# A hybrid decoder step on one core: the experts' units put into one stream, with a seventh place for pieces

## The chip, the cores and the metric

The kernel runs on one core of a Trainium2 chip. Its time is the device time of one execution in microseconds. Three runs of the kernel before took 1849.35, 1850.91 and 1858.44 us; the median is 1850.91 us.

## The reference

One step of a two-layer decoder trunk over 256 prompt tokens and 8 sample tokens, 264 in all, in float32 with a model width of 1024. The first layer is a gated DeltaNet mixer with a dense SwiGLU; the second is a gated MLP mixer with a mixture of eight SwiGLU experts, of which each token uses two. Both layers attend to 256 memory tokens. The change lies in the mixture of experts, in the steps just ahead of it and in the last layer norm:

```python
def swiglu(x, w_gu, w_down):
    F = w_down.shape[-2]
    gu = x @ w_gu
    return (jax.nn.silu(gu[..., :F]) * gu[..., F:]) @ w_down

def moe_swiglu(x, w_router, w_gu, w_down):
    logits = jnp.einsum('btd,de->bte', x, w_router).astype(jnp.float32)
    top_val, top_idx = lax.top_k(logits, TOP_K)
    gates = jax.nn.softmax(top_val, axis=-1)
    ...
    for e in range(N_EXP):
        y = y + combine[..., e:e + 1] * swiglu(x, w_gu[e], w_down[e])
    return y

x = layer_norm(ALPHA * x + h, ln1_g[i], ln1_b[i])
f = moe_swiglu(x, moe_router[j], moe_w_gu[j], moe_w_down[j])
x = layer_norm(ALPHA * x + f, ln2_g[i], ln2_b[i])
```

D_FF is 3584, so one expert has 44 MB of weights, and all eight are read.

## The kernel before

Each engine has its own program, and semaphores order the work between them. The mixture computes every expert for a tile of up to 128 of its tokens.

**Units.** The weights of one expert are cut into 42 units of 128 x 2048 numbers (1 MB), in the order of ORDER (line 266): for each chunk c of 512 hidden columns (seven of them, c = 0 to 6) gate, up, gate, up, and behind these four the two down units of chunk c - 1. The last two units of an expert are the down units of chunk 6, with no gate or up unit ahead of them. I write g00 for the first gate unit of chunk 0, u61 for the second up unit of chunk 6, d60 and d61 for the last two down units.

**A unit's way.** SyncE issues the load of a unit into one of six places (`half_slots`; `expert_unit` of SyncE), once the unit that had the place six units before is split. ScalarE copies the place into `split_w[.., 0, ..]`, rounded to the shorter float format of TensorE (`unit_hi`), once TensorE has used the unit three before, since there are three such buffers. VectorE writes the remainder into `split_w[.., 1, ..]` (`unit_lo`). TensorE then runs 12 matmuls of 128 x 512 (`expert`, line 2384, through the helper of line 1780). With the matmuls of a chunk's gate and up done, ScalarE computes silu (line 1126), VectorE the product `hgu`, TensorE four transposes of it (line 1777, `transpose_h`), and ScalarE and VectorE split the transposed rows into `split_he` (`hidden_T`) for the down units.

**From one expert to the next.** Behind d51 TensorE transposes `hgu` of chunk 6 and then the next expert's token rows (`gather`, eight transposes). It waits for `split_he` and runs d60 and d61. ScalarE and VectorE split the gathered rows (`gathered_hi`, `gathered_lo`) between the next expert's first units, and ScalarE copies the finished sums out of PSUM (`copy_y`, line 1109). Experts 0 to 6 run in a loop on each engine, expert 7 is written out behind it. Each engine works strictly in its order, and a load of ScalarE's activation table stands where the program's next function isn't known to be in the loaded table, as at the head of the loop.

**Before the experts.** `residual(1)` adds the output projection to the stream column block by column block on VectorE, then norm, router and ranking follow. Only after these do ScalarE and VectorE split the first three units. The first expert's rows are gathered by 48 matmuls.

**The last expert and the end.** SyncE stores each expert's rows to `y_sent_rows`. When seven are stored, GpSimd gathers for every token the row of its first pick into `x1r` (line 794) and, once VectorE has added these (`add_pick`, line 1689, three additions in a row), that of its second pick into the same buffer; VectorE adds again. The last expert's own rows are scattered by matmuls: VectorE marks the slots (`select`, line 1660), TensorE transposes the marks (`selection_T`) at the expert's third unit. At the end comes the layer norm of 256 + 8 rows, the eight sample rows first: VectorE scales them, GpSimd multiplies and adds the two vectors (lines 799 and 800), while VectorE does the other two tiles (lines 1760 and 1761).

## Time and profile before

| | |
|---|---|
| median of three runs | 1850.91 us |
| profiled execution | 1857.38 us |
| its span, first to last instruction | 1855.6 us |
| TensorE matmul busy | 1735.9 us (94%) |
| VectorE busy | 1244.8 us (67%) |
| ScalarE busy | 969.8 us (52%) |
| DMA mean over the span | 261 GB/s |
| mean granted clock of TensorE | 0.948 of full speed |

The profiled execution took 1857.38 us, its span 1855.6 us; 1.8 us lie around it. The experts run from 846 to 1828 us of the span. A share over the whole span mixes this with stages that have other limits, so the stage has to be read by itself. In a timeline each row is a run of like instructions: start, length, engine, source line, tiles, and in brackets the engine's idle time ahead of it with what ended it. Times are from the span's start.

### The profile page before, as it was taken

The page shows a single profiled execution, that of the slowest core. Times are in us where ns is not written, and L with a number is a line of the kernel's source. Part 1 is how long each engine was busy: PE and PEld are TensorE (multiplying, and loading weights), DVE is VectorE, ACT ScalarE, POOL GpSimd, SP SyncE. Part 2 cuts the span into 40 slices and gives each one's busy share as a digit, 9 for nine tenths or more (in the row PEclk, how much of TensorE's full clock was granted, in tenths as well). Part 3 has the DMA queues.
Part 4 walks back from the last instruction along what each step waited for, and adds up shares of the span by engine and source line. Part 5 has one row for each costly group of instructions (what it writes and reads, how often), then busy time and mean ns, then how long its engine had stood idle before and what let it go on. Part 6 is the DMA issues. An engine that isn't in the chain of part 4 may idle for free.

```text
span 1855.6 us, 23525 instructions
## 1 busy us (share of the span) xinstructions
PE 1735.9 (94%) x8909; PEld 1455.3 (78%) x8910; DVE 1244.8 (67%) x1128; ACT 969.8 (52%) x853; POOL 121.4 (7%) x115
## 2 busy tenths in 40 slices
PE   8999798669999999979999999999999999999984
PEld 6867777569999967867887878878788788787863
DVE  3461355446556640237888888888888888888886
ACT  1342012133333232135777777777777777777762
POOL 4000152000000010002000000000000000000121
PEclk9997688889999999878999999999999999999997
DMA  7533002058888452128999999999999999999990
GB/s 273 192 136 105 1 1 69 10 187 311 292 290 232 141 201 91 55 106 295 393 362 371 387 341 397 376 356 392 349 384 377 354 393 375 357 392 338 395 344 25
DMA packets 217429, 484.52 MB, mean 261 GB/s; under 512 B 7606, under 2 KB 38475, under 8 KB 217315
## 3 DMA queue, kind: packets, MB, share of 16 engines
q1 hardware_dynamic: 205648, 439.99, 65.8%
q0 software_dynamic: 10880, 41.36, 6.5%
q10 hardware_dynamic: 830, 2.21, 0.3%
q8 instruction: 47, 0.77, 0.2%
q14 instruction: 24, 0.20, 0.0%
HBM read 452.43 MB, written 31.24 MB: 261 GB/s over the span
## 4 chain that ended last, share of the span: by engine, by line
PE 69%; DVE 7%; issue 2%; ACT 2%; DMA 0%; POOL 0%; DVEq 0%; ACTq 0%
PE ps L1780 68%; DVE split_w L1175 3%; PE ps L1777 2%; ACT split_w L1092 1%; DVE sb L1175 1%; DVE sb L1421 1%; DMA sb<-y_sent_rows,rowidx 0%; POOL sb L794 0%; ACT sb L959 0%; DVE sb L1689 0%; DVE split_he L1175 0%; ACT sb L1126 0%; DVE sb L1760 0%; DVE sb L1761 0%; DVE sb L1749 0%
## 5 line engine op out<-in xcount | busy, mean ns | idle before, releaser
L1175 DVE TENSOR_TENSOR split_w<-half_slots,split_w 128x2048 fp32r<-128x2048 f32 x378 | 859.5, 2289 | 211.7 <-ACT split_w L1092 131.3
L1092 ACT ACTIVATE split_w<-half_slots 128x2048 fp32r<-128x2048 f32 x336 | 643.1, 1919 | 171.8 <-PE ps L1780 171.7
L1780 PE MATMUL ps<-split_w,split_xe 128*128 128x512 f32 x2688 | 642.7, 395 | 9.8 <-DVE split_w L1175 9.8
L1780 PEld LDWEIGHTS ps<-split_w,split_xe 128*128 128x128 f32 x2688 | 501.8, 189 | 123.2 <-DVE split_w L1175 20.0
L1780 PE MATMUL ps<-sb 128*128 128x264 f32 (+12 forms) x2232 | 470.9, 373 | 42.3 <-DVEq L1423 10.5
L1780 PEld LDWEIGHTS ps<-sb 128*128 128x128 f32 (+6 forms) x2232 | 378.7, 213 | 130.1 <-issue 51.9
L1780 PE MATMUL ps<-split_w,split_he 128*128 128x512 f32 x1344 | 314.8, 390 | 9.7 <-DVE split_he L1175 9.7
L1780 PEld LDWEIGHTS ps<-split_w,split_he 128*128 128x128 f32 x1344 | 251.7, 188 | 63.5 <-DVE split_w L1175 9.5
L1780 PE MATMUL ps<-x_hi,split_w 128*128 128x264 f32 x896 | 164.9, 286 | 9.8 <-DVE split_w L1175 9.8
L1780 PEld LDWEIGHTS ps<-x_hi,split_w 128*128 128x128 f32 x896 | 140.2, 191 | 10.0 <-DVE split_w L1175 10.0
L982 ACT ACTIVATE split_w<-half_slots 128x2048 fp32r<-128x2048 f32 x42 | 80.2, 1913 | 94.0 <-PE ps L1780 94.0
L1780 PE MATMUL ps<-x_lo,split_w 128*128 128x264 f32 x448 | 127.8, 285 | 0.0
L1175 DVE TENSOR_TENSOR sb<-sb,ps 128x384 f32<-128x384 f32 (+2 forms) x172 | 94.4, 567 | 46.7 <-PE ps L1780 41.9
L1777 PE MATMUL ps<-sb 128*128 128x128 f32 (+5 forms) x582 | 89.3, 295 | 22.6 <-DVEq L1371 8.4
L1777 PEld LDWEIGHTS ps<-sb 128*128 128x128 f32 (+5 forms) x582 | 73.8, 151 | 42.3 <-issue 18.2
L1780 PEld LDWEIGHTS ps<-x_lo,split_w 128*128 128x128 f32 x448 | 85.0, 190 | 0.0
L1780 PE MATMUL ps<-split_h,split_w 128*128 128x264 f32 x672 | 83.2, 285 | 0.0
L1780 PEld LDWEIGHTS ps<-split_h,split_w 128*128 128x128 f32 x672 | 82.7, 188 | 0.0
L794 POOL DMA_INDIRECT sb<-y_sent_rows,rowidx x6 | 17.3, 2890 | 927.8 <-DMA y_sent_rows<-sb 873.1
L1126 ACT ACTIVATE sb<-ps 128x512 f32<-128x512 f32 x56 | 33.6, 600 | 54.2 <-PE ps L1780 54.1
L954 ACT ACTIVATE sb<-sb 128x528 f32<-128x528 f32 x12 | 7.5, 643 | 93.8 <-DVE sb L1440 93.8
L928 ACT ACTIVATE sb<-ps 128x384 f32<-128x384 f32 x24 | 11.6, 491 | 71.9 <-PE ps L1780 52.2
(239 smaller groups left out, 646.8 us busy)
## 6 DMA issues: line engine op xcount, KB each, us to landing
half_slots<-in_moe_w_gu SPq DMA_DIRECT2D x224, 1024.0 KB, 7.5
half_slots<-in_moe_w_down SPq DMA_DIRECT2D x112, 1024.0 KB, 7.3
half_slots<-in_ffn_w_gu SPq DMA_DIRECT2D x28, 1024.0 KB, 6.3
half_slots<-in_ffn_w_down SPq DMA_DIRECT2D x14, 1024.0 KB, 6.8
sb<-in_a_w_in SPq DMA_DIRECT2D x6, 2048.0 KB, 15.2
sb<-in_w_out SPq DMA_DIRECT2D x4, 2048.0 KB, 9.0
x_sent_rows<-sb POOLq DMA_DIRECT2D x4, 2048.0 KB, 11.7
y_sent_rows<-sb POOLq DMA_DIRECT2D x4, 2048.0 KB, 11.9
```

Of the source, the lines that this page charges most:

```text
L794: pool.indirect_dma_start(x1r[r, t, :], None, y_sent, where).then_inc(sig(f"y_back{pick}"), 16)
L928: free(act.activation(pair(Y, i), src, ACT.Copy), "Y", n, s, i)
L954: act.activation(sq[:, k, :], yT[:, k, :], ACT.Square).then_inc(sig("ln_squared"), 1)
L982: act.activation(split_w[:, u % SPLITS, 0, :], halves[half], ACT.Copy).then_inc(sig("unit_hi"), 1)
L1092: act.activation(split_w[:, u % SPLITS, 0, :], halves[half], ACT.Copy).then_inc(sig("unit_hi"), 1)
L1126: act.activation(hsil[:, c % 2, :], ps[:, c % 2, :], ACT.Silu).then_inc(sig("silu_ready"), 1)
L1175: return dve.tensor_tensor(o, x0, x1, op)
L1421: step(dve.reciprocal(sq[:, part, :], sq[:, part, :]))
L1777: return pe.transpose(o, i, ident[0:n, 0:n])
L1780: return pe.matmul(o, l, r, start=start, stop=stop)
```

## The change

The 42 units of each expert are numbered on in one stream by `off`; `unit_at` says which unit of which expert stands at an offset. Offsets 40 and 41 are g00 and u00 of the next expert, 42 and 43 are d60 and d61 of this one. On TensorE the next expert's gather moves ahead of d50, and behind the transposes of chunk 6 come g00 and u00 of the next expert, then d60 and d61. The bodies of the loops on TensorE, ScalarE and VectorE now run from offset 2 to 43, and `copy_y` stands at the end of ScalarE's body.

There are seven places for pieces: the seventh lies where attention buffers were, and its first load waits for them. The splits of the first three units move ahead: on ScalarE before the norm behind the output projection, on VectorE one each ahead of the first three additions of `residual(1)`.

Both picks are gathered one after the other, the second into buffers of its own (`second`); the six additions stand singly behind the splits at offsets 17 to 22 of the last expert. In the last layer norm VectorE does all three tiles, the eight sample rows last, and GpSimd has no part; `add_y` and `scatter` take the same order. The core of the diff, with lines that changed only in a name left out:

```diff
+TURN = UNITS - 2
+def unit_at(off):
+    if off < TURN:
+        return 0, off
+    if off < UNITS:
+        return 1, off - TURN
+    if off < UNITS + 2:
+        return 0, off - 2
+    return 1, off - UNITS
...
-EXPERT_HALVES = (4, 5, 0, 1, 2, 3)
+EXPERT_HALVES = (4, 5, 6, 0, 1, 2, 3)
+AHEAD = len(EXPERT_HALVES)
+DENSE_LOADS = (NG,) * HALVES + (0,)
...
+        halves.append(alias("late_half", UNIT, base=arena0 + 10704)[:, :])
...
+        second = [xT.rearrange("p a b -> p (a b)")[:, t * D:(t + 1) * D] for t in range(TT)] + [xe_rows]
+        picked = [[x1r[:, t, :] for t in range(3)], second]
...
-            for u in range(HALVES):
-                sp.wait_ge(slabs_used, last_use(1, EXPERT_HALVES[u] // 2))
-                expert_unit(0, None, u)
+            for u in range(AHEAD):
+                if EXPERT_HALVES[u] < HALVES:
+                    sp.wait_ge(slabs_used, last_use(1, EXPERT_HALVES[u] // 2))
+                else:
+                    sp.wait_ge(sig("attn_done"), 2)
+                expert_unit(0, None, u, u)
             with sp.Fori(0, NE - 1) as e:
-                for u in range(HALVES, UNITS):
-                    if u == 2 * HALVES:
+                for off in range(AHEAD, UNITS + AHEAD):
+                    if off == 2 * AHEAD:
                         store_y(e, e + 1)
-                    if u == 3 * HALVES:
+                    if off == 3 * HALVES:
                         sp.wait_ge(sig("x_scattered"), 16 * 6)
                         expert_rows(e + 1, e + 1, 0)
-                    expert_unit(e, e, u)
-                for u in range(HALVES):
-                    expert_unit(e + 1, e + 1, u)
...
-                if pick:
-                    pool.wait_ge(sig("pick_added"), 3)
                 for t in range(3):
                     r = slice(0, P if t < TT else NS)
                     where = bass.IndirectOffsetOnAxis(rowidx[r, pick, t:t + 1], 0)
-                    pool.indirect_dma_start(x1r[r, t, :], None, y_sent, where).then_inc(sig(f"y_back{pick}"), 16)
-            s_row = acc[0:NS, TT, :]
-            pool.wait_ge(sig("ln_bc_landed"), 32)
-            pool.wait_ge(sig("s_scaled"), 1)
-            step(pool.tensor_tensor(s_row, s_row, ln_bc[0:NS, 0, :], ALU.mult))
-            step(pool.tensor_tensor(s_row, s_row, ln_bc[0:NS, 1, :], ALU.add))
-            pool.sem_inc(sig("fin_s_ready"), 1)
+                    pool.indirect_dma_start(picked[pick][t][r, :], None, y_sent, where).then_inc(sig(f"y_back{pick}"), 16)
...
+            def unit_hi(t, off):
+                if t is not None:
+                    act.wait_ge(sig("units_used"), t * UNITS + (UNITS + off - SPLITS + 1))
+                half, loads = expert_landed(off)
+                act.wait_ge(half_landed[half], (0 if t is None else t * 16 * (UNITS // AHEAD)) + loads)
+                act.activation(split_w[:, off % SPLITS, 0, :], halves[half], ACT.Copy).then_inc(sig("unit_hi"), 1)
+            act.wait_ge(sig("attn1_lent_back"), 1)
+            for u in range(SPLITS):
+                if u == SPLITS - 1:
+                    wait_full(act, "mixed", GB // 2 - 1)
+                unit_hi(None, u)
             norm(1, 0, LN_PARTS[1, 0])
...
+            def after_unit(t, off):
+                later, u = unit_at(off)
+                kind, c, i = ORDER[u]
+                if (kind, i) == ("gate", 1) and not later:
+                    act.wait_ge(sig("units_used"), t * UNITS + (UNITS + off + 1))
+                    act.wait_ge(sig("h_ready"), t * NG + (c - 2 + NG + 1))
+                    act.activation(hsil[:, c % 2, :], ps[:, c % 2, :], ACT.Silu).then_inc(sig("silu_ready"), 1)
+                    if c:
+                        hidden_T(t, c - 1)
+            def lone_expert(t, first):
+                for off in range(first, UNITS - 2):
+                    after_unit(t, off)
+                    if off + SPLITS < UNITS:
+                        unit_hi(t, off + SPLITS)
                 hidden_T(t, NG - 1)
-            act.wait_ge(sig("attn1_lent_back"), 1)
-            for u in range(SPLITS):
-                unit_hi(None, u)
             gathered_hi(0)
+            for off in (SPLITS, SPLITS + 1):
+                unit_hi(0, off)
             with act.Fori(0, NE - 1) as e:
-                expert(e)
-                unit_hi(e + 1, 0)
-                gathered_hi(e + 1)
-                unit_hi(e + 1, 1)
+                for off in range(2, UNITS + 2):
+                    after_unit(e, off)
+                    unit_hi(e, off + SPLITS)
+                    if off == ORDER.index(("up", NG - 1, 1)):
+                        gathered_hi(e + 1)
+                    if off == TURN - 1:
+                        hidden_T(e, NG - 1)
                 copy_y(e)
-                unit_hi(e + 1, 2)
-            expert(NE - 1)
+            lone_expert(NE - 1, 2)
...
             def residual(lay):
                 for c in range(KT):
+                    if lay and c < SPLITS:
+                        unit_lo(0, c)
                     free(dve.scalar_tensor_tensor(yT[:, c, :], xT[:, c, :], ALPHA, take(dve, "out", lay, c)[:, 0:NT], ALU.mult, ALU.add), "out", lay, c)
...
-            def add_pick(pick):
+            def add_pick(pick, t):
                 dve.wait_ge(sig(f"y_back{pick}"), 48)
+                if pick:
+                    dve.wait_ge(sig("pick_added"), t + 1)
                 g = (g1, g2)[pick]
-                for t in range(3):
-                    r = slice(0, P if t < TT else NS)
-                    dve.scalar_tensor_tensor(acc[r, t, :], x1r[r, t, :], g[r, t:t + 1], acc[r, t, :], ALU.mult, ALU.add).then_inc(sig("pick_added"), 1)
-            def expert(t, last=False):
-                for u in range(SPLITS, UNITS):
-                    kind, c, i = ORDER[u - SPLITS]
-                    if last and u == 2 * SPLITS:
+                r = slice(0, P if t < TT else NS)
+                dve.scalar_tensor_tensor(acc[r, t, :], picked[pick][t][r, :], g[r, t:t + 1], acc[r, t, :], ALU.mult, ALU.add).then_inc(sig("pick_added"), 1)
...
+            def lone_expert(t, first):
+                for off in range(first, UNITS - 2):
+                    if off == SPLITS:
                         selection_T(t)
-                    if isinstance(t, int) and u == 5 * HALVES:
-                        add_pick(0)
-                    if isinstance(t, int) and u == 6 * HALVES:
-                        dve.wait_ge(sig("pick_added"), 3)
-                        add_pick(1)
...
-                    unit_lo(t, u)
+                    after_expert_unit(t, off)
+                    if off + SPLITS < UNITS:
+                        unit_lo(t, off + SPLITS)
+                    if isinstance(t, int) and 17 <= off < 23:
+                        add_pick(*divmod(off - 17, 3))
                 hidden_T(t, NG - 1)
-            unit_lo(0, 0)
-            unit_lo(0, 1)
             gathered_lo(0)
-            unit_lo(0, 2)
+            for off in (SPLITS, SPLITS + 1):
+                unit_lo(0, off)
             with dve.Fori(0, NE - 1) as e:
-                expert(e)
-                unit_lo(e + 1, 0)
-                gathered_lo(e + 1)
-                unit_lo(e + 1, 1)
-                unit_lo(e + 1, 2)
+                for off in range(2, UNITS + 2):
+                    after_expert_unit(e, off)
+                    unit_lo(e, off + SPLITS)
+                    if off == ORDER.index(("up", NG - 1, 1)):
+                        gathered_lo(e + 1)
+                    if off == TURN - 1:
+                        hidden_T(e, NG - 1)
             select(NE - 1, 0, NE - 1)
-            expert(NE - 1, True)
+            lone_expert(NE - 1, 2)
...
-                if t == TT:
-                    dve.tensor_scalar(rows[t], rows[t], mv[r, t, 0:1], rs3[r, t:t + 1], ALU.subtract, ALU.mult).then_inc(sig("s_scaled"), 1)
-                else:
-                    step(dve.scalar_tensor_tensor(rows[t], rows[t], mv[r, t, 0:1], ln_bc[r, 0, :], ALU.subtract, ALU.mult))
-                    dve.scalar_tensor_tensor(rows[t], rows[t], rs3[r, t:t + 1], ln_bc[r, 1, :], ALU.mult, ALU.add).then_inc(sig("fin_ready"), 1)
+                step(dve.scalar_tensor_tensor(rows[t], rows[t], mv[r, t, 0:1], ln_bc[r, 0, :], ALU.subtract, ALU.mult))
+                dve.scalar_tensor_tensor(rows[t], rows[t], rs3[r, t:t + 1], ln_bc[r, 1, :], ALU.mult, ALU.add).then_inc(sig("fin_ready"), 1)
...
+            def lone_expert(t, first):
+                for u in range(first, UNITS):
                     if u == 2:
-                        pe.wait_ge(sig("xe_split"), t * 2 + 2)
-                        if last:
-                            selection_T(t)
-                    if last and (kind, c, i) == ("gate", 2, 0):
+                        selection_T(t)
+                    if u == ORDER.index(("gate", 2, 0)):
                         pe.wait_ge(sig("selT_ready"), t + 1)
...
+                    if u == TURN:
+                        transpose_h(t, NG - 1)
+                    expert_unit(t, u, NE)
+            for u in range(2):
+                expert_unit(0, u, 1)
             with pe.Fori(0, NE - 1) as e:
-                expert(e, True, e + 1)
-            expert(NE - 1, False, NE, True)
+                for u in range(2, TURN):
+                    expert_unit(e, u, e + 1)
+                    if u == ORDER.index(("up", NG - 1, 1)):
+                        gather(e + 1)
+                transpose_h(e, NG - 1)
+                for off in range(TURN, UNITS + 2):
+                    later, u = unit_at(off)
+                    expert_unit(e + later, u, e + 1, before=UNITS * later, off=off)
+            lone_expert(NE - 1, 2)
```

## Rows read from the trace of the kernel before

**Rows 1.** Stretches by window: length, busy time of each engine, clock, DMA share, GB/s.
```profile
1090.00:1210.00 120.00, 118.46 (x536) 96.92 (x536) 103.96 (x58) 90.50 (x62) 0.00 (x0) 1.00 1.01 372
```

**Rows 2.** Waits, 850 to 1830 us: who, for whom, total us, times, longest.
```profile
ACT split_w L1092 <- PE ps L1780: 171.7, 241, 1.7
...
PE ps L1780 <- DVE split_he L1175: 9.7, 8, 1.8
```

**Rows 3.** Timeline of one steady block: start, us, engine, instruction [idle before].
```profile
894.43 8.33 PE L1780 MATMUL ps<-split_w,split_xe 128*128 128x512 f32 x36
...
902.60 0.60 PE L1777 MATMUL ps<-sb 128*128 128x128 f32 x4
...
906.00 1.92 ACT L1092 ACTIVATE split_w<-half_slots 128x2048 fp32r<-128x2048 f32 x1 [0.24 <-PE ps L1780]
...
908.01 0.68 DVE L1175 TENSOR_TENSOR sb<-sb,ps 128x512 f32<-128x512 f32 x1
908.60 4.48 DVE L1175 TENSOR_TENSOR split_w<-half_slots,split_w 128x2048 fp32r<-128x2048 f32 x2
...
911.24 8.32 PE L1780 MATMUL ps<-split_w,split_xe 128*128 128x512 f32 x36
```

**Rows 4.** Timeline, first units of the second expert.
```profile
969.80 8.51 PE L1780 MATMUL ps<-split_w,split_xe 128*128 128x512 f32 x36
970.07 1.03 ACT L1109 ACTIVATE sb<-ps 128x1024 f32<-128x1024 f32 x1 [0.88 <-PE ps L1780]
...
978.41 1.28 ACT L1126 ACT_TABLE_LOAD   x1 [0.47 <-PE ps L1780]
...
984.49 5.84 PE L1780 MATMUL ps<-split_w,split_xe 128*128 128x512 f32 x24 [0.22 <-DVE split_w L1175]
...
993.35 5.60 PE L1780 MATMUL ps<-split_w,split_he 128*128 128x512 f32 x24
```

**Rows 5.** Timeline of TensorE where the second expert turns into the third.
```profile
1082.82 1.47 PE L1777 MATMUL ps<-sb 128*128 128x128 f32 x12
1085.40 5.73 PE L1780 MATMUL ps<-split_w,split_he 128*128 128x512 f32 x24 [1.11 <-DVE split_he L1175]
1090.96 8.52 PE L1780 MATMUL ps<-split_w,split_xe 128*128 128x512 f32 x36
```

**Rows 6.** Stretches by window, a catching-up one of 5 us.
```profile
890.00:895.00 5.00, 5.00 (x24) 4.14 (x23) 5.00 (x4) 3.33 (x3) 0.00 (x0) 1.00 1.04 399
```

**Rows 7.** Timeline of the last expert.
```profile
1703.07 0.56 PE L1777 MATMUL ps<-sb,sel 128*128 128x128 f32 x3 [0.51 <-DVE sel L1660]
...
1721.01 2.68 POOL L794 DMA_INDIRECT sb<-y_sent_rows,rowidx  x1 [873.07 <-DMA y_sent_rows<-sb]
```

**Rows 8.** Timeline of the last expert, where the sent rows are added.
```profile
1782.08 7.18 POOL L794 DMA_INDIRECT sb<-y_sent_rows,rowidx  x1 [53.51 <-DVE sb L1689]
...
1784.06 3.02 PE L1780 MATMUL ps<-split_w,split_xe 128*128 128x512 f32 x12 [2.02 <-DVE split_w L1175]
...
1800.08 3.67 DVE L1689 SCALAR_TENSOR_TENSOR sb<-sb 128x1024 f32<-128x1024 f32 x3 [2.75 <-DMA sb<-y_sent_rows,rowidx]
...
1806.00 5.11 PE L1780 MATMUL ps<-split_w,split_xe 128*128 128x512 f32 x12 [4.84 <-DVE split_w L1175]
```

**Rows 9.** Stretches by window, TensorE alone, inside the longest stall.
```profile
1804.00:1805.00 1.00, 0.00 (x0) 0.50 0.69 279
```

**Rows 10.** Timeline of the tail.
```profile
1842.60 3.46 DVE L1760 SCALAR_TENSOR_TENSOR sb<-sb 128x1024 f32<-128x1024 f32 x1
...
1850.77 1.28 DVE L1761 SCALAR_TENSOR_TENSOR sb<-sb 128x1024 f32<-128x1024 f32 x1
...
1852.48 0.57 ACTq L1167 DMA_DIRECT2D out_y_sample<-sb  x1
```

**Rows 11.** Timeline, before the first expert.
```profile
778.81 0.43 DVE L1428 SCALAR_TENSOR_TENSOR sb<-sb,ps 128x264 f32<-128x264 f32 x1 [3.20 <-PE ps L1780]
...
846.33 10.79 PE L1780 MATMUL ps<-split_w,split_xe 128*128 128x512 f32 x36
```

More of the change, by code:

```diff
@@ L473, in hybrid_step @@
         landed = [sig(f"slot{s}_landed") for s in range(SLOTS)]
-        half_landed = [sig(f"half{h}_landed") for h in range(HALVES)]
+        half_landed = [sig(f"half{h}_landed") for h in range(AHEAD)]
         slabs_used = sig("slabs_used")
@@ L488, in take, with wait_full @@
             return ps[:, bank, :]
+        def wait_full(eng, *name):
+            bank, before = bank_of[name]
+            eng.wait_ge(bank_full[bank], before + 1)
         def free(ins, *name):
@@ L1154, in _ @@
                             gathered_hi(t)
-                            expert(t)
+                            lone_expert(t, 0)
                             y_hi(t)
-            for n, tt in enumerate((2, 0, 1)):
+            for n, tt in enumerate((0, 1, 2)):
                 np_ = P if tt < 2 else NS
@@ L1739, in _ @@
                             gathered_lo(t)
-                            expert(t, True)
+                            lone_expert(t, 0)
                             y_lo(t)
@@ L1745, in _ @@
             rows = [acc[0:P if t < TT else NS, t, :] for t in range(3)]
-            for t in (2, 0, 1):
+            for t in range(3):
                 r = slice(0, P if t < TT else NS)
@@ L2376, in scatter @@
                     cols = slice(512 * half, 512 * half + 512)
-                    for tt in (2, 0, 1):
+                    for tt in range(3):
                         m = P if tt < TT else NS
@@ L2437, in _ @@
                             gather(t)
-                            expert(t, False, NE, True)
+                            lone_expert(t, 0)
                             scatter(t)
```

128 lines of the change are left out of this document (58 added, 70 removed).

## The prediction

> **What bounds the kernel now.** The page's busy shares name TensorE (94%), but a share doesn't tell whether a stall is left, so I read the expert stage, 846 to 1828 us, by windows first. In a stretch of one expert TensorE works 118.5 of 120 us at full clock, while the DMA share is 1.01 [rows 1]: two resources look full. The waits tell which binds. ScalarE, which meets the landed pieces, is held up by TensorE alone (171.7 us in 241 waits, no piece among them), and TensorE's own waits name VectorE, for the split of `split_he` eight times, 1.1 us each at a turn [rows 2, 5]. So TensorE binds, and only its stalls can be won.
>
> A block of six units repeats after 911.24 - 894.43 = 16.81 us; less 0.60 for the transposes that is 2.70 us a unit [rows 3]. An expert without stalls is thus 7 x 16.81 + 0.87 for the gather (1.47 for twelve transposes less 0.60 for four) = 118.5 us [rows 3, 5]. From one expert's start to the next it is 1090.96 - 969.80 = 121.16 [rows 4, 5]. The missing 2.7 us stand in two places: 1.1 ahead of d60 and some 0.2 behind it [rows 5], and in the first eight units, which with one set of transposes should take 22.2 us and take 993.35 - 969.80 = 23.55, so 1.35 more [rows 4].
>
> **The turn.** I lay out the new order by hand, from 0 at the end of u61, with 2.70 us a unit on TensorE, 1.92 a copy on ScalarE, 2.24 to 2.29 a remainder on VectorE and 0.2 from TensorE's end to ScalarE's start [rows 3]. TensorE: gather to 0.9, d50, d51 to 6.3, transposes to 6.9, g00 to 9.6, u00 to 12.3, d60 to 15.0, d61 to 17.7. ScalarE copies g00's piece from 0.2 to 2.1, then the gathered rows to 3.2; VectorE, after the product (0.7), has g00 split by 5.1, the rows by 6.3, both before 6.9. u00 is split by 8.6 (due 9.6), d60 by 10.9, the transposed rows by 11.5 (due 12.3), d61 by 14.1 (due 15.0), g01 by 16.7 (due 17.7). Nothing is late; the least cover is 0.6 us, at the gathered rows. So the 1.1 + 0.2 = 1.3 us go. If VectorE were later than that cover, the stall would stand ahead of g00 or d60 instead: the gain lies between 0 and 1.3 a turn, and I take all of it, since every due time is met.
>
> **The loop's head.** What is late next is the sixth unit, u10. Its piece is copied only behind the first silu, and ahead of that silu ScalarE loads its table: from the load's start at 978.41 to u10's start at 984.49 pass 6.1 us [rows 4]. In the changed loop the copy of the sums (1.03 [rows 4]) ends at about 20.8, behind the copy for g10; g01 ends at 20.4, so the load starts at 20.8 and u10 at 26.9, due at 25.8: 1.1 us late, and g11 another 0.2. Together 1.3, against 1.35 now. The one load fewer (the copies at the loop's head now follow the silu) buys nothing, because this chain holds u10 either way. Bounds: 0 if the load moved ahead of its wait (6.1 less 1.3 makes u10 punctual), 2.6 with a second load. I take 1.3, from the row. The Trainium skill (ScalarE: Activation LUTs, What ACT_TABLE_LOAD costs) gives a drain of 1.38 us on top of each load; by it u10 would be 2.5 us late at every turn and the sum 9.7 us worse. The 6.1 us of the row hold all that a load costs, and the measurement decides.
>
> So a period falls from 121.16 to about 119.9. Six turns at 1.25 and 1.0 for the first expert (whose early stalls are smaller): **8.5 us won**.
>
> **The seventh place and the early splits.** The first unit starts at 846.33 with no idle time ahead, straight behind the matmuls of the gather [rows 11]: no piece and no split was late there. Ten pieces instead of eight will have landed by then, and that buys nothing. The three remainders (2.3 each) stand in `residual`, one ahead of each of the first three additions, and VectorE sits idle 3.20 us ahead of the second of these [rows 11], and as long ahead of those behind it, for the projection's next block. They fit into that wait; should the first copies come late, five more blocks with the same idle time take up the delay, and the norm isn't moved. Without that cover it would cost 7 us. Two fewer remainders behind the ranking meet nobody who waits. SyncE's loads keep their order of use; store and row load stay a unit or two from where they were. I take 0 for all of it, between -1 and +1.
>
> **The last expert.** Here the change adds a wait. `select` stands behind VectorE's loop, and that loop now ends with the split of g10, whose copy waits for the end of d61. TensorE's program goes from d61 to `selection_T`, ahead of g01. From d61's end at 17.7: copy to 19.8, remainder to 22.1, marks to 22.8, TensorE goes on at 22.9. That is 5.2 us of idle TensorE, where 0.51 stood [rows 7]; queued behind it is the whole last expert. A stall of 2.02 us left the next twelve matmuls at their 3.02 us, one of 4.84 us made them 5.11, with the clock granted at 0.50, that is 1.2 GHz [rows 8, 9]. So I add 2.1 us, and 0.2 for starting again, as behind the stall at d60. Loss: 5.2 + 2.1 + 0.2 - 0.5 = 7.0.
>
> The sent rows should come back in time. GpSimd starts the first gather 17.9 us behind the marks' transposes now [rows 7]; SyncE issues the last store two units later, so some 23 us. Three gathers take 18.0 us from the first issue to the addition, which waited for them (1782.08 to 1800.08 [rows 8]): first pick 41 us behind the marks, second at most 59. By units they are wanted 52 and 64 us behind the marks.
>
> The additions cost TensorE 2.02 + 4.84 + 2.1 of slower clock + 0.4 of starting again = 9.4 us now [rows 8]. One addition is 1.22 us (3.67 / 3 [rows 8]), six are 7.3. VectorE has 1.7 us free in a block of 16.8 (six remainders at 2.29, the product and the split of the transposed rows at 0.68 each are 15.1 [rows 3]). Laid out by hand, with one addition behind each remainder at offsets 17 to 22, the units at 22 to 26 are late by 1.4, 0.7, 0.7, 0.7 and 1.0, in all **4.5 us**, no stall as long as the one that kept the clock. Bounds: 3.9 (two blocks' free time used) and 9.4 (as now). Won: 4.9. With the wait for the marks the last expert becomes **2.1 us longer**.
>
> **The tail.** VectorE's two passes over the first tile take about 3.4 us each while GpSimd works (3.46), and 1.28 alone [rows 10]. Now it does three tiles alone, 2.8 us each with the reciprocal, and starts about 1.1 us ahead of 1842.60, since the sample tile's single pass no longer stands there (an estimate from the 1.28 of a pass): done at 1849.9 instead of 1850.77 + 1.28 = 1852.05. Last is the store of eight rows; before, that store was issued at 1852.48 behind a larger one [rows 10]. I take **2.6 us won**, between 2.0 and 3.1.
>
> **The sum.** -8.5 + 2.1 - 2.6 = -9.0 us. The profiled execution took 1857.4, 1.8 of it around the span, and would take 1848.4. It stands 6.5 us above the median of the runs, 1850.9, so the forecast is **1841.9 us**, 0.49% less. A change of 0.5%, 9.3 us, is about what a measurement of this kernel can tell from none; the runs before already lie 9 us apart.
>
> **The rivals.**
>
> A. *The DMA binds once TensorE's stalls are gone.* An expert moves 44.0 MB of pieces and 1.05 MB of rows; in 119.9 us that is 376 GB/s, and the DMA share is full at 372 [rows 1]. Against it: 399 GB/s over a stretch in which pieces were caught up [rows 6], and no wait of ScalarE for a piece [rows 2]. If it held, or if the stall only moved to g00 or d60, the 8.5 us stay away: 1850.4. The Trainium skill (DMA: Bandwidth & Descriptors, Where 436 GB/s comes from) lets about 358 GB/s bind a transfer from HBM; at that an expert would need 126 us, more than the 121.16 it takes now, so the trace disagrees, for one core running alone.
>
> B. *u10 isn't late*, because the table load runs before its wait or g10's early split gives more room. For it: only 1.1 us are missing. Against: in the trace the load starts only after TensorE's unit. Another 7 x 1.3 = 9.1 us: 1832.8.
>
> C. *Slower: the stall ahead of u10 lengthens until the clock falls.* One more load of 1.28 us or as much queueing on ScalarE brings the stall from 1.1 to 2.4 us. Rows show that 2.02 keeps the clock and 4.84 loses it [rows 8, 9], so it decides from somewhere between. Each of seven turns then pays 1.3 + 2.1 = 3.4 us: 24 us, 1866. For it: ScalarE has three extra pieces of work here (sums, load, silu). Against: the loads become fewer.
>
> D. *The last expert pays more*: the additions leave TensorE so ragged that the clock falls once or twice (2.1 each), or the rows of the second pick come late. 1845.
>
> **Chances.** Forecast 0.53 with a range of its own from 1837 to 1847, of which 0.28 lies beyond 0.5% faster and 0.25 within; A 0.14, within; B 0.17, faster; C 0.10, slower; D 0.06, within. Faster 0.45, same 0.45, slower 0.10. From 1832 to 1851 the range takes in nearly all of the forecast, half of B, most of A and all of D, some 0.8; C is left out.
>
> **What would show it.** Right: between d51 and d61 of each expert TensorE's timeline has no idle time over 0.3 us, and from one expert's start to the next pass about 119.9 us; ahead of u10 stand 1.1 us behind VectorE, with one table load in each loop; ahead of the marks' transposes one stall near 5.2 us, and the clock at 0.5 behind it; the six additions singly, with stalls below 2 us. Wrong: ScalarE waiting for pieces (A), no gap at u10 (B), a lower clock at the turns (C), or a period that stays at 121.

## The result, and the profile after

The changed kernel takes 1841.44 us (median of 13 runs, 1839.61 to 1846.97), the kernel before 1853.0 in 13 runs beside it: a ratio of 0.9934, 95% interval 0.9922 to 0.9947, so 0.5 to 0.8% faster. The forecast was 1841.9, at 0.49% just inside the bound of 0.5%; the gain lies outside it.

The profiled executions differ by more, 1843.15 against 1857.38 us, since the time of the code ahead of the experts, which the change leaves alone but for three splits and the seventh place, varies: the first unit starts at 843.39 us here and at 846.33 before [rows 11], and in the ten experiments' traces anywhere from 840.15 to 849.55. I therefore compare stages, counted from the first unit. From there to the end of the span passed 1855.6 - 846.33 = 1009.3 us before and 1841.3 - 843.39 = 997.9 us after, 11.4 less, which is nearly the medians' 11.6.

First TensorE's timeline of the changed kernel (start, us, engine, instruction, [idle time before]): the first unit, then a turn and what is behind it, answering to [rows 4, 5]:

```profile
843.39 16.24 PE L1814 MATMUL ps<-split_w,split_xe 128*128 128x512 f32 x60
...
953.25 1.04 PE L1811 MATMUL ps<-sb 128*128 128x128 f32 x8
954.05 5.70 PE L1814 MATMUL ps<-split_w,split_he 128*128 128x512 f32 x24
959.59 0.60 PE L1811 MATMUL ps<-sb 128*128 128x128 f32 x4
959.94 5.71 PE L1814 MATMUL ps<-split_w,split_xe 128*128 128x512 f32 x24
965.49 5.60 PE L1814 MATMUL ps<-split_w,split_he 128*128 128x512 f32 x24
970.93 8.32 PE L1814 MATMUL ps<-split_w,split_xe 128*128 128x512 f32 x36
980.05 5.86 PE L1814 MATMUL ps<-split_w,split_xe 128*128 128x512 f32 x24 [0.80 <-DVE split_w L1203]
...
1072.96 1.04 PE L1811 MATMUL ps<-sb 128*128 128x128 f32 x8
```

Gather, d50 and d51, transposes, g00 and u00, d60 and d61, three units: one unbroken row of matmuls, where 1.11 us stood ahead of d60. The gathers follow each other every 119.66 to 119.71 us (the last row is the next one); before it was 121.17 to 121.23 us. I call this the period. The one stall left in an expert is ahead of u10. ScalarE's timeline of the same place shows what holds it, one table load between the copy of the sums and the silu:

```profile
972.95 1.00 ACT L1133 ACTIVATE sb<-ps 128x1024 f32<-128x1024 f32 x1
973.97 1.28 ACT L1150 ACT_TABLE_LOAD   x1
975.27 0.60 ACT L1150 ACTIVATE sb<-ps 128x512 f32<-128x512 f32 x1
975.76 5.52 ACT L1086 ACTIVATE split_w<-half_slots 128x2048 fp32r<-128x2048 f32 x3
```

The waits from 850 to 1825 us (who, for whom, total us, times, longest), answering to [rows 2], hold no wait for a piece; the first and third of these rows are the two that stood there:

```profile
ACT split_w L1086 <- PE ps L1814: 197.3, 263, 4.7
...
PE ps L1814 <- DVE split_w L1203: 6.8, 10, 0.8
...
PE ps L1814 <- DVE split_he L1203: 3.0, 3, 1.8
```

The window (length, busy time of each engine, clock, DMA share, GB/s) answers to [rows 1]: TensorE 119.20 of 120 us.

```profile
1080.00:1200.00 120.00, 119.20 (x543) 98.38 (x542) 104.92 (x59) 90.71 (x61) 0.00 (x0) 1.00 1.01 375
```

The last expert on TensorE, answering to [rows 7, 8]: the wait for the marks, two of the five stalls by the additions, and the last two units.

```profile
1694.05 0.89 PE L1811 MATMUL ps<-sb,sel 128*128 128x128 f32 x3 [4.86 <-DVE sel L1690]
1694.87 15.61 PE L1814 MATMUL ps<-split_w,split_xe 128*128 128x512 f32 x60
...
1753.78 2.96 PE L1814 MATMUL ps<-split_w,split_xe 128*128 128x512 f32 x12 [0.54 <-DVE split_w L1203]
...
1767.86 4.38 PE L1814 MATMUL ps<-split_w,split_he 128*128 128x512 f32 x18 [0.99 <-DVE split_he L1203]
...
1809.46 7.38 PE L1814 MATMUL ps<-split_w,split_he 128*128 128x512 f32 x24 [1.82 <-DVE split_he L1203]
```

0.51 us ahead of the marks have become 4.86, and the 2.02 and 4.84 us that the additions cost have become stalls under 1 us. In the first window below, at the marks, the granted clock is 0.50 (1.2 GHz); in the second too, in the midst of the last d60:

```profile
1692.00:1696.00 4.00, 1.95 (x6) 1.40 (x7) 2.00 (x3) 0.05 (x1) 0.00 (x0) 0.50 1.03 382
...
1811.00:1812.00 1.00, 1.00 (x4) 0.81 (x3) 0.00 (x0) 0.00 (x0) 0.00 (x0) 0.50 0.00 0
```

The tail, answering to [rows 10]: VectorE's first pass over the first tile takes 1.28 us where 3.46 stood, and the last store is issued 2.2 us ahead of the span's end, where it was 3.1.

```profile
1831.05 1.28 DVE L1794 SCALAR_TENSOR_TENSOR sb<-sb 128x1024 f32<-128x1024 f32 x1
...
1837.78 1.27 DVE L1795 SCALAR_TENSOR_TENSOR sb<-sb 8x1024 f32<-8x1024 f32 x1
...
1839.08 0.54 ACTq L1195 DMA_DIRECT2D out_y_sample<-sb  x1
```

The 11.4 us, cut at the same edges: from the first unit to where TensorE waits for the marks 10.4 less (856.2 to 845.8); from there to the last selection's products 2.5 more (126.6 to 129.1); from those to the end 3.4 less (26.4 to 23.0). The last selection's products begin with these rows, the first of the kernel before, the second of the changed one:

```profile
1829.16 2.96 PE L1780 MATMUL ps<-split_y,selT 128*8 128x512 f32 x12 [1.41 <-DVE split_y L1175]
```

```profile
1818.25 3.06 PE L1814 MATMUL ps<-split_y,selT 128*128 128x512 f32 x12 [1.41 <-DVE split_y L1203]
```

### The profile page after: what moved, and what is told of

Same layout as the page of the kernel before. It is cut to its first block, busy times and chain, and to the rows that moved or that the text cites. A ratio compares the mean times of both kernels' runs of the same rounds, so it can differ in the third digit from the quotient of the medians.

```text
span 1841.3 us, 23518 instructions
## 1 busy us (share of the span) xinstructions
PE 1729.7 (94%) x8909; PEld 1453.8 (79%) x8910; DVE 1244.0 (68%) x1129; ACT 960.6 (52%) x846; POOL 108.2 (6%) x113
## 4 chain that ended last, share of the span: by engine, by line
PE 72%; DVE 5%; ACT 3%; issue 2%; ACTq 0%; DVEq 0%
PE ps L1814 70%; PE ps L1811 2%; DVE split_w L1203 2%; ACT split_w L1086 1%; DVE sb L1449 1%; ACT sb L978 0%; DVE sb L1720 0%; DVE sb L1203 0%; ACT sb L1133 0%; ACT sb L1150 0%; DVE sb L1786 0%; DVE sb L1794 0%; DVE sb L1795 0%; DVE sb L1483 0%; DVE sb L1711 0%
## 5 line engine op out<-in xcount | busy, mean ns | idle before, releaser
L1203 DVE TENSOR_TENSOR split_w<-half_slots,split_w 128x2048 fp32r<-128x2048 f32 x330 | 752.9, 2290 | 192.6 <-ACT split_w L1086 111.7
L1086 ACT ACTIVATE split_w<-half_slots 128x2048 fp32r<-128x2048 f32 x288 | 551.3, 1919 | 167.7 <-PE ps L1814 167.4
L1814 PEld LDWEIGHTS ps<-split_w,split_xe 128*128 128x128 f32 x2688 | 502.2, 189 | 115.4 <-DVE split_w L1203 11.6
L1814 PEld LDWEIGHTS ps<-sb 128*128 128x128 f32 (+6 forms) x2232 | 374.9, 211 | 128.8 <-issue 51.1
L1001 ACT ACTIVATE split_w<-half_slots 128x2048 fp32r<-128x2048 f32 x42 | 80.1, 1912 | 94.0 <-PE ps L1814 94.0
L1203 DVE TENSOR_TENSOR split_w<-late_half,split_w 128x2048 fp32r<-128x2048 f32 x48 | 109.9, 2290 | 18.1 <-ACT split_w L1086 18.1
L1086 ACT ACTIVATE split_w<-late_half 128x2048 fp32r<-128x2048 f32 x48 | 92.2, 1920 | 29.9 <-PE ps L1814 29.9
L820 POOL DMA_INDIRECT sb<-y_sent_rows,rowidx x6 | 12.3, 2051 | 876.9 <-DMA y_sent_rows<-sb 875.4
```

Source lines behind the costliest of these rows:

```text
L820: pool.indirect_dma_start(picked[pick][t][r, :], None, y_sent, where).then_inc(sig(f"y_back{pick}"), 16)
L1001: act.activation(split_w[:, u % SPLITS, 0, :], halves[half], ACT.Copy).then_inc(sig("unit_hi"), 1)
L1086: act.activation(split_w[:, off % SPLITS, 0, :], halves[half], ACT.Copy).then_inc(sig("unit_hi"), 1)
L1203: return dve.tensor_tensor(o, x0, x1, op)
L1814: return pe.matmul(o, l, r, start=start, stop=stop)
```

## The experiments

Each kernel was timed in five rounds beside the kernel before, whose median was 1852.7 to 1855.1 us in these batches. Since the start of the experts moves by some us from run to run, the stage from the first unit to the end of the span, of one profiled execution each, tells more than the median. Taken against the kernel before in the same batch, the medians move as the stages do within 2.5 us, but for the last kernel, whose median gains 5 us less than its stage. "d60" is the time of the last expert's d60 and d61 behind the stall of 1.82 us: 5.7 us at full clock, 7.4 where the clock fell.

| kernel | median us | ratio to before, 95% | period | stage | d60 |
|---|---|---|---|---|---|
| before | 1853.0 | | 121.2 | 1009.3 | 5.73 |
| changed | 1841.44 | 0.9934 (0.9922-0.9947) | 119.7 | 997.9 | 7.38 |
| old order of units | 1853.41 | 0.9985 (0.9969-1.0001) | 121.0 | 1006.1 | 5.74 |
| loop written out | 1832.66 | 0.9881 (0.9862-0.9900) | 118.5 | 988.7 | 5.73 |
| early selection | 1839.0 | 0.9914 (0.9895-0.9932) | 119.7 | 992.0 | 7.34 |
| additions apart | 1841.18 | 0.9933 (0.9911-0.9955) | 119.7 | 994.7 | 5.73 |
| one more load | 1858.95 | 1.0034 (1.0021-1.0047) | 122.8 | 1015.6 | 7.35 |
| old tail | 1846.98 | 0.9967 (0.9954-0.9981) | 119.7 | 1001.5 | 7.37 |
| six places | 1844.56 | 0.9950 (0.9933-0.9966) | 119.7 | 998.9 | 7.32 |
| late splits | 1841.59 | 0.9940 (0.9920-0.9959) | 119.7 | 997.9 | 7.33 |
| three edits | 1826.66 | 0.9856 (0.9836-0.9875) | 118.5 | 982.0 | 7.37 |
| five edits | 1823.88 | 0.9835 (0.9815-0.9855) | 118.5 | 975.2 | no stall |

**The old order of units.** `unit_at`, the gather's place and the transposes as before:

```diff
-    if off < TURN:
-        return 0, off
     if off < UNITS:
-        return 1, off - TURN
-    if off < UNITS + 2:
-        return 0, off - 2
+        return 0, off
...
```

> The changed kernel with the order of units, the gather of the next expert and the transposes of h put back as they were; the seven places, the early splits, the selection behind the loop and the tail stay. Theory (the gain of the experts is the stall around d60 at each turn, 1.5 us in each of seven periods): the period from g00 to g00 goes from 119.7 back to about 121.2 us, the stalls of 1.1 and 0.2 us stand again at the turn, and the time rises by 8 to 10.5 us over the changed kernel's 1841.4, to about 1851. Rival (the period is shorter because of the seventh place or the early splits, not the order): the period stays at 119.7 to 120.0 and the time rises by less than 2 us.

TensorE's timeline of that kernel at a turn:

```profile
1076.60 1.47 PE L1807 MATMUL ps<-sb 128*128 128x128 f32 x12
1079.18 5.75 PE L1810 MATMUL ps<-split_w,split_he 128*128 128x512 f32 x24 [1.11 <-DVE split_he L1199]
1084.76 13.76 PE L1810 MATMUL ps<-split_w,split_xe 128*128 128x512 f32 x60
1099.33 5.82 PE L1810 MATMUL ps<-split_w,split_xe 128*128 128x512 f32 x24 [0.80 <-DVE split_w L1199]
```

The 1.11 us are back and the stall ahead of u10 stays. The stage is 8.2 us longer, 9.9 if the 1.6 us are counted that the clock took from the changed kernel at d60 and left here. The median is 12.0 us above the changed kernel's, 9.9 if each is taken against the kernel before in its batch. The order is what shortened the experts, and not the places and splits; only some 0.14 us of the 1.50 a period stay won without it, and no run shows by what.

**ScalarE's loop written out.**

```diff
-            with act.Fori(0, NE - 1) as e:
+            for e in range(NE - 1):
```

> The changed kernel with ScalarE's loop over the experts 0 to 6 written out, so that no loop head stands between two experts; nothing else is changed. Theory (u10 starts 1.2 us late in each expert because the table load of 1.28 us stands in the chain that splits its weights): if the load goes with the loop, the chain is 1.3 us shorter, u10 is due before it is held, no idle time of TensorE is left in the expert but 0.1 us, the period falls from 119.7 to about 118.5 us and the time by 7 x 1.2 = 8.4 us, to about 1833. Rival A (the transfers set the period by then): the table load goes but ScalarE or VectorE waits for DMAs, and the period stays above 119.3; less than 3 us gained. Rival B (the load does not come from the loop's head): the rows still show it in each expert, and the time is the same within 1.5 us.

In that kernel's timeline, first ScalarE at the start of the second expert, then TensorE at the start of the third:

```profile
971.30 1.00 ACT L1133 ACTIVATE sb<-ps 128x1024 f32<-128x1024 f32 x1
972.20 0.60 ACT L1150 ACTIVATE sb<-ps 128x512 f32<-128x512 f32 x1
972.70 1.91 ACT L1086 ACTIVATE split_w<-half_slots 128x2048 fp32r<-128x2048 f32 x1
```

```profile
1082.34 5.60 PE L1814 MATMUL ps<-split_w,split_he 128*128 128x512 f32 x24
1087.78 13.77 PE L1814 MATMUL ps<-split_w,split_xe 128*128 128x512 f32 x60
```

No load stands between the sums and the silu, u10 follows without a gap (60 matmuls in one row), and every period is 118.50 us, the length of an expert without stalls. The window says the same, TensorE busy 120 of 120 us, and the transfers keep up:

```profile
1080.00:1200.00 120.00, 120.00 (x549) 99.48 (x548) 106.08 (x60) 90.72 (x60) 0.00 (x0) 1.00 1.03 379
```

The stage is 9.2 us shorter, 7.9 of them up to the wait for the marks (1680.4 - 842.6 = 837.9 us against 845.8), the rest in the last expert: the clock held at d60, worth 1.6, while the 60 matmuls behind the marks took 16.10 us, 0.5 more than in the changed kernel. The load was the holder of u10, and rival A's bound on the transfers isn't reached at this period either.

**The selection ahead of the loop.**

```diff
+            select(NE - 1, 0, NE - 1)
             gathered_lo(0)
...
-            select(NE - 1, 0, NE - 1)
             lone_expert(NE - 1, 2)
```

> The changed kernel with the last expert's selection put ahead of VectorE's loop over the units again, at its old place before the gathered rows' low parts. Theory (the selection behind the loop costs 4.3 us of idle TensorE, and 1.9 us because the granted clock falls to 0.5 at that idle time): the marks' transposes wait under 0.6 us, the clock stays at 1.00 into the last expert, and the time falls by 5.5 to 6.5 us, to about 1835.5. Rival (the rows of the last expert are late for another reason as well, such as the selection's inputs, or VectorE gives the time back by splitting later): the idle time at the marks stays above 2 us or an equal stall stands at the units behind, and under 3 us are gained.

TensorE's timeline there:

```profile
1695.45 0.53 PE L1811 MATMUL ps<-sb,sel 128*128 128x128 f32 x3
1695.91 14.02 PE L1814 MATMUL ps<-split_w,split_xe 128*128 128x512 f32 x60
```

The wait is gone altogether, and the next 60 matmuls take 14.02 us instead of 15.61. The stage is 6.0 us shorter, as expected. The median is only 2.4 less (4.5 against the kernel before in its batch, whose median was 1855.1), with intervals that overlap: the start of the experts, at 849.55 us in this kernel's profiled execution, moves by as much as the edit is worth. By the stage the theory holds; the median by itself would not show it.

**The additions apart.**

```diff
+PICKS_AT = (17, 21, 24, 27, 30, 33)
...
-                    if isinstance(t, int) and 17 <= off < 23:
-                        add_pick(*divmod(off - 17, 3))
+                    if isinstance(t, int) and off in PICKS_AT:
+                        add_pick(*divmod(PICKS_AT.index(off), 3))
```

> The changed kernel with the six additions of the last expert at units 17, 21, 24, 27, 30 and 33 of it in place of six units in a row (17 to 22). Theory (the last expert's down and up units lose 4.1 us to VectorE, whose additions of 1.27 us come every 3.4 to 4.0 us where a unit has little to spare): spread by three units or more, VectorE catches up between two of them, the stretch from d00 to the last transposes of h goes from 93.6 to 90.5 to 91.0 us, and the time falls by 2.5 to 3 us, to about 1838.6. Rival (the loss is the sum of the additions' own times, or that of the gathers, however they lie): the stretch stays above 92.8 us and less than 0.8 us is gained.

TensorE's timeline in the last expert, the stalls ahead of d60 left out:

```profile
1744.24 5.75 PE L1815 MATMUL ps<-split_w,split_he 128*128 128x512 f32 x24 [0.22 <-DVE split_he L1204]
...
1767.54 8.41 PE L1815 MATMUL ps<-split_w,split_xe 128*128 128x512 f32 x36 [0.73 <-DVE split_w L1204]
```

A third stall, of 0.76 us, follows at 1785.35: 1.71 us in three stalls, where the changed kernel has 2.46 in five. From d00 to the last transposes of h pass 92.0 us (1802.25 - 1710.25) instead of 93.6, so the edit is worth 1.6, less than the 2.5 to 3 expected; the other 1.7 of the stage's 3.3 are the clock at d60. The median, 1841.18, shows none of it, and 1838.6 was expected; the gain rests on the one profiled execution. VectorE has 1.7 us free in a block of six units, and two additions in a block (2.4 us) overdraw that wherever they lie: theory and rival each have a part of it.

**One more table load.**

```diff
             with act.Fori(0, NE - 1) as e:
+                act.activation(dtop, ones[:, 0:3], ACT.Exp)
```

> The changed kernel with one more small activation of another function (Exp on a few columns of ones, into a scratch place) at the head of ScalarE's loop over the experts, so that one more table load stands in the chain that splits u10's weights; the output is not touched. Theory: the chain from the first load to u10 grows from 6.1 by 1.3 to 1.6 us, u10's idle time from 0.8 to 2.1 to 2.5 us, the granted clock stays at 1.00, the period goes from 119.7 to 121.0 to 121.4 and the time to about 1851. Rival (the slower case of the prediction, that the clock falls at this idle time): the units behind u10 show a granted clock of 0.5 and take 7 us or more in place of 5.7, the period is 123 or more and the time 1863 or more.

ScalarE at the start of the second expert:

```profile
978.55 1.28 ACT L1166 ACT_TABLE_LOAD   x1
979.85 0.21 ACT L1166 ACTIVATE sb<-sb 128x3 f32<-128x3 f32 x1
980.06 1.28 ACT L1150 ACT_TABLE_LOAD   x1
981.35 0.60 ACT L1150 ACTIVATE sb<-ps 128x512 f32<-128x512 f32 x1
```

TensorE at the start of the third, and a window behind the stall:

```profile
1107.40 7.33 PE L1815 MATMUL ps<-split_w,split_xe 128*128 128x512 f32 x24 [2.30 <-DVE split_w L1204]
```

```profile
1108.00:1110.00 2.00, 2.00 (x7) 0.54 0.66 142
```

The chain grew by 1.50 us (from 6.08 to 7.58) and the stall from 0.80 to 2.30. The second expert's units behind it still took 5.83 us and its period was 121.3; from the third on the clock fell to 0.54 in that window, the next 24 matmuls took 7.3 us, and the periods are 122.8. So rival C's mechanism is real and was one load away; its price is 1.5 us for the stall and 1.5 for the clock, not 1.3 + 2.1. The time, 1858.95 us, lies between the 1851 of the theory, which had the clock hold, and the 1863 of the rival.

**The old tail.**

```diff
-            for n, t in enumerate((0, 1, 2)):
+            for n, t in enumerate((2, 0, 1)):
...
+            step(pool.tensor_tensor(s_row, s_row, ln_bc[0:NS, 0, :], ALU.mult))
+            step(pool.tensor_tensor(s_row, s_row, ln_bc[0:NS, 1, :], ALU.add))
```

> The changed kernel with the final normalisation in the old order (sample rows first) and the sample rows' scale and shift on GpSimd again. Theory (the tail's 2.6 us come from there): the stretch from the first row of the last selection's products to the end of the span goes from 24.4 back to 27.0 to 27.8 us; the stages ahead of it are the same, and the time is 2.4 to 3.4 us above the changed kernel's. Rival (the end is set by the output transfers, however VectorE lies): the stretch stays within 0.8 us of 24.4.

VectorE's timeline of that tail:

```profile
1832.70 3.46 DVE L1807 SCALAR_TENSOR_TENSOR sb<-sb 128x1024 f32<-128x1024 f32 x1
1836.20 3.24 DVE L1808 SCALAR_TENSOR_TENSOR sb<-sb 128x1024 f32<-128x1024 f32 x1
```

Counted from the products' first row to the end, the tail takes 26.6 us against 23.0 (the expectation's 24.4 begins 1.4 us earlier, at y's split): 3.6 us more, a little above what was expected (the median is 5.5 above the changed kernel's, where at most 3.4 was expected). The end follows what VectorE does, and not the output transfers alone. The edit puts back GpSimd's part and the order of the tiles together, so the two aren't told apart; the long passes of VectorE (3.46 and 3.24 us) are the ones beside which GpSimd works.

**Six places.**

```diff
-EXPERT_HALVES = (4, 5, 6, 0, 1, 2, 3)
+EXPERT_HALVES = (4, 5, 0, 1, 2, 3)
```

> The changed kernel with six places for pieces of the experts' weights in place of seven. Theory (the seventh place is worth nothing, since no unit waits for a transfer): the period from g00 to g00 stays at 119.7 within 0.2 us, no engine waits for a weight transfer, and the time is the same within 1.5 us. Rival (the transfers bind, and the shorter period is had only with the seventh place): waits for DMAs appear on ScalarE or VectorE, the period is 120.2 us or more, and the time rises by 3.5 us or more.

The period is the same to 0.03 us. But ScalarE does wait for pieces, five times, all of them in the last expert from 1737 to 1752 us (the waits of that kernel, 850 to 1825 us):

```profile
ACT split_w L1086 <- DMA half_slots<-in_moe_w_gu: 3.2, 4, 1.0
...
ACT split_w L1086 <- DMA half_slots<-in_moe_w_down: 1.4, 1, 1.4
```

There, ahead of d20, a stall of 1.41 us stands where the changed kernel has 0.22, and the stage is 1.0 us longer (the median 3.1, where at most 1.5 was expected). So the seventh place is worth nothing at the turns and about 1 us in the last expert, if that: the kernel with the early selection has seven places and waits three times there as well, with a stall of 1.16 us.

**The splits behind the ranking.**

```diff
-                    if lay and c < SPLITS:
-                        unit_lo(0, c)
...
+            unit_lo(0, 0)
+            unit_lo(0, 1)
...
```

The third remainder goes behind the gathered rows' split, and ScalarE's copies move likewise.

> The changed kernel with the first three units' weights split behind the router's ranking again, as in the kernel before; all else stays. Theory (the early splits are worth nothing, since VectorE and ScalarE have them done well ahead of the first unit either way): the first unit follows the last product ahead of it without an idle time above 0.3 us, the first expert's units lose at most 0.5 us in all, and the time is the same within 1.5 us. Rival (they take the selection or the first units off a path): an idle time of 1 us or more stands ahead of the first unit or of one of the next ten, and the stretch from the last product ahead of the first unit to g00 of the second expert grows by that.

TensorE's timeline ahead of the first unit:

```profile
827.61 15.03 PE L1815 MATMUL ps<-sb 128*128 128x128 f32 x48 [0.89 <-issue]
842.57 16.27 PE L1815 MATMUL ps<-split_w,split_xe 128*128 128x512 f32 x60
```

No idle time ahead of the first unit, 0.75 us ahead of the first expert's u10 as in the changed kernel, and a stage of 997.9 us, the changed kernel's own: nothing won, nothing lost.

**Three edits together**: the loop written out, the early selection and the additions apart.

> The changed kernel with three edits together: ScalarE's loop over the experts written out, the last expert's selection ahead of VectorE's loop, the six additions at units 17, 21, 24, 27, 30 and 33. Theory (the three gains stand at three places and add): the stretch from the first unit to the end of the span goes from the changed kernel's 997.9 to 981 to 983 us (7.5 for the loads, 6.0 for the selection, 1.6 for the additions, of the 1.6 us that the clock cost at the last expert's d60 none or all), and the time is 1825, within 1822 to 1829. Rival (one gain moves into another's wait, as when the transfers bind once the period is 118.5): the stretch stays above 985 us.

The stage is 982.0 us and the median 1826.66. The three add up within 0.7 us: 15.9 us of stage, against 7.6, 6.0 and 1.6 singly (15.2 together) when all are compared with the clock lost at d60, as it was here. The stall of 1.16 us ahead of d20 that the early selection had by itself is 0.23 here.

**Two more in the last expert.** Three additions go behind the last split, and the last transposes of h move one unit ahead, on all three engines:

```diff
-PICKS_AT = (17, 21, 24, 27, 30, 33)
+PICKS_AT = (21, 27, 33)
...
+                    if off == TURN - 2:
+                        hidden_T(t, NG - 1)
                     if off + SPLITS < UNITS:
                         unit_lo(t, off + SPLITS)
...
-                hidden_T(t, NG - 1)
+                if isinstance(t, int):
+                    for n in range(3, 6):
+                        add_pick(*divmod(n, 3))
...
-                    if u == TURN:
+                    if u == TURN - 1:
                         transpose_h(t, NG - 1)
```

> The kernel with the three edits together, and two more in the last expert alone: three of the six additions at units 21, 27 and 33 and the other three behind the last split of weights, where VectorE was idle for 8 us; and the last group's transposes of h, with their two splits, one unit earlier, ahead of the splits of the last unit's weights. Theory (the 1.82 us ahead of the last expert's d60 come from the order on VectorE, where that split stands behind the weights of d60 and d61; the clock falls there only because of that idle time): the waits of 0.23, 0.74 and 0.76 us and that of 1.82 us go, d60 takes 5.7 us, the stretch from the first unit to the end of the span goes from 982.0 to 976.5 to 978.5 us, and the time from 1826.7 to about 1822. Rival (the waits move: d61 waits for its weights, which are now split later, or the additions behind the last split hold back y's split): at least half of the 5.2 us stands as idle time at d61 or ahead of the products of the last selection, and the stretch stays above 979.5.

TensorE's timeline of the end:

```profile
1786.10 2.88 PE L1820 MATMUL ps<-split_w,split_he 128*128 128x512 f32 x12
1788.96 0.66 PE L1817 MATMUL ps<-sb 128*128 128x128 f32 x4
1789.37 8.45 PE L1820 MATMUL ps<-split_w,split_he 128*128 128x512 f32 x36
1799.23 3.06 PE L1820 MATMUL ps<-split_y,selT 128*128 128x512 f32 x12 [1.41 <-DVE split_y L1205]
```

d50, the transposes, and d51 to d61 in one row: from the first unit to y's split TensorE waits for nobody. The stage is 975.2 us, 1.3 under what was expected, and the median 1823.88 (1819.09 to 1827.14), 1.7% less than before. By the medians alone the step from 1826.66 isn't clear, since the intervals overlap; and the two edits were run together, so what each is worth isn't shown. The waits named in the expectation were worth 3.55 us and the clock 1.6 of the stage's 6.8.

## Why the prediction was right, step by step

**The turn.** It held: 1.50 us a period came out, 1.25 were forecast. The old order brings the 1.1 us back. The 0.25 between lie in the early units, forecast to lose 1.3 us and losing 1.2, and in rows of 0.1 us and less that the layout by hand doesn't resolve. Counted from the end of u61, at 953.25, the layout's times came out too: the second expert's load starts at 20.7 us (20.8 forecast) and u10 at 26.8 (26.9). Over seven periods that is 10.4 won instead of 8.5, the largest error of the sum.

**The loop's head.** The chain held in each link: load to u10 6.08 us against 6.1, stall 0.80 and 1.2 with what follows, against 1.1 and 1.3. Taking the load away gave 1.2 us an expert and a second one took 1.5, so the load was rightly named as the holder. The 1.28 us of a load are all it costs here: in the doubled case the next instruction starts 1.30 us behind the first load's start and 1.29 behind the second's. The drain of 1.38 us that the Trainium skill (ScalarE: Activation LUTs, What ACT_TABLE_LOAD costs) adds to each load appears in no row.

**Rival A.** An expert of 45.05 MB in 118.5 us is 380 GB/s, and ScalarE waited for no piece at that pace: the transfers have room beyond what the change used. Waits for pieces were seen only in the last expert, of the kernel with six places and of that with the early selection. The Trainium skill (DMA: Bandwidth & Descriptors, Where 436 GB/s comes from) lets 358 GB/s bind; the measurement disagrees, for one core alone.

**Rival B** was wrong as to the changed kernel; its price, 9.1 us, measured 7.9 where the load was taken away.

**Rival C** did not come about, but its limit for the clock was misread. From a stall of 2.02 us that kept the clock and one of 4.84 that lost it, it put the limit between the two; 1.82 us lost it in the changed kernel's last expert.

**The seventh place and the early splits**: 0 forecast; the runs show 0 for the splits and 0 to 1 for the place.

**The last expert.** 2.1 longer forecast, 2.5 measured, of three parts. The wait for the marks cost 4.3 of idle time and 1.9 of clock, 6.3 together, against 7.0. TensorE went on there 22.7 us behind the end of u61, 22.9 forecast. The sent rows came in time, as forecast: no addition waits for them. From d00 to the last transposes of h the additions cost 4.1 us (93.55 less the 89.45 without stalls), against 4.5; before it was 9.5 (98.99), against 9.4. The third part was not forecast: the last d60, behind a stall of 1.82 us that stood there before as well, lost the clock, 1.6 us. Rival D names such a case; its cause is not the additions: with them in a row the clock held at d60 in two kernels and fell in six, with them apart it held in one and fell in one.

**The tail.** 3.4 us, forecast 2.6 and at most 3.1. Counted from the products to VectorE's last row it is 2.1, as forecast (2.15; its own rows fell by 2.35, from 10.54 to 8.19). Mis-sized was what lies behind it: from VectorE's last row to the end of the span pass 2.25 us instead of 3.55, 1.3 less where the forecast left 0.45 (2.6 less 2.15). The large store's issue ended 0.4 us behind VectorE's last row before and ends 2.3 us ahead of it now; that this is the cause isn't shown, since no run varied the stores alone.

**The sum.** In the stages -11.4 for -9.0 forecast. That the forecast of the time came out within 0.5 us is luck: it did so only because the median of three runs that it started from, 1850.9, lies 2.1 us under that of thirteen.

## What to carry to other kernels

Fill a turn between two loops with units of the next one, and then look for what is late next: here a table load at a loop's head, worth 8 us and gone with one written-out loop. A step put behind a loop on one engine waits for that loop's last work; what depends on nothing in it belongs ahead. Compare by stages cut at the same rows where the code ahead of them varies by more than the effect.

## What the runs showed of the hardware that was not expected

The granted clock doesn't follow from the length of an idle time alone. Behind the same 1.82 us ahead of the last d60, with the same rows just in front, it stayed at 1.00 in three changed kernels (old order, loop written out, additions apart; 5.73 to 5.74 us) and fell to 0.50 in seven executions (7.32 to 7.38 us). In these seven it fell only once matmuls ran again, 0.3 to 1.5 us behind the stall; behind the 4.84 and 4.86 us it had fallen before TensorE went on. Behind 2.30 us it stayed once and fell at the next five turns; behind 0.80 it never fell. What decides between the two is open: each kernel left one profiled execution, and no run varied the moment of the stall alone. The fall costs 1.5 to 1.65 us in these cases and 1.9 to 2.4 behind the long waits, so an idle time near 2 us is to be priced with and without it.
